# A third raw buffer for the later plain tiles, and the down projection's low parts on VectorE

### What does this kernel compute?

```python
hf = _rms(x, g_ffn[l])                      # x: 512 tokens x 1024, f32
x = x + (jax.nn.silu(hf @ w_gate[l]) * (hf @ w_up[l])) @ w_down[l]   # D_FF = 2816
return _rms(x, g_final)
```

### What was edited?

Plain tiles from `T_DVE` (the first tile of the second pair) on use the three raw buffers of the ring; high and low parts keep two buffers. The first load into `raw_c` waits for `rstd_ready`, a wait that so far stood at the first tile of the forms; the others wait for the low part three tiles back, where it was two. The low parts of the down projection's first 11 units are all made by VectorE, whole; four of them stand among VectorE's work for the last turn and the last hidden sums. TensorE and SyncE wait for VectorE's count accordingly.

```diff
-L_DN = T_DVE
+L_DN = T_ST - T_DVE + ST_TILES
...
+        def plain_raw(t):
+
+            if t < T_DVE:
+                return raw[:, t % RAW, :], raw_loaded[t % RAW]
+            return ring_raw[(t - T_DVE) % 3], ring_loaded[(t - T_DVE) % 3]
...
             def next_weights(t):
-                tile_low(sp, t - RAW)
+                if t == T_DVE:
+                    sp.wait_ge(rstd_ready, 2)
+                else:
+                    tile_low(sp, t - (RAW if t < T_DVE else 3))
...
             def load_forms(n):
-                if n == 0:
-                    sp.wait_ge(rstd_ready, 2)
-                elif n < 3:
+                if n < 3:
                     tile_low(sp, T_ST - 3 + n)
...
# GpSimd
-            for k in UNIT_POOL:
-                pool.wait_ge(w_rounded, R_DN + k - 1)
-                r, hi, lo = unit_raw[UNIT_SLOT[k]], fv(unit_hi[SPLIT_SLOT[k]]), unit_lo[SPLIT_SLOT[k]]
-                if k == 0:
-                    nc.gpsimd.tensor_tensor(lo, r, hi, ALU.subtract).then_inc(w_ready, 1)
-                    continue
-                for c, done in ((slice(WB, TILE), unit_half), (slice(0, WB), w_ready)):
-                    nc.gpsimd.tensor_tensor(lo[:, c], r[:, c], hi[:, c], ALU.subtract).then_inc(done, 1)
...
# ScalarE
             def round_weights(t, m=0, per=0):
                 slot = t % NS
-                act.wait_ge(raw_loaded[slot], 16 * (per // 2) * m + 16 * (t // 2))
+                of, loaded = plain_raw(t)
+                if t < T_DVE:
+                    act.wait_ge(loaded, 16 * (per // 2) * m + 16 * (t // 2))
+                else:
+                    n = t - T_DVE
+                    act.wait_ge(loaded, (16 * (T_DVE // 2 - 1) if n % 3 else 0) + 16 * (n // 3 + 1))
                 act.wait_ge(w_used, per * m + (t + 1 - NS))
-                nc.scalar.activation(w_hi[:, slot, :], raw[:, slot, :], ACT.Copy).then_inc(w_rounded, 1)
+                nc.scalar.activation(w_hi[:, slot, :], of, ACT.Copy).then_inc(w_rounded, 1)
...
# VectorE
+            def low_unit(k):
+
+                dve.wait_ge(w_rounded, R_DN + k - 1)
+                tt(unit_lo[SPLIT_SLOT[k]], unit_raw[UNIT_SLOT[k]], fv(unit_hi[SPLIT_SLOT[k]]), ALU.subtract
+                   ).then_inc(w_ready_dve, 1)
...
                 combine(turn, 11, g21, g21, gc, ALU.add)
                 if turn + 1 < TURNS:
                     low_weights(n + 7)
+                else:
+                    low_unit(0)
                 combine(turn, 12, g12, gd, u2_st[0][:, :], ALU.subtract)
                 dve.wait_ge(ff_silu, 2 * i + 1)
                 combine(turn, 12, a21, a21, g11, ALU.mult)
                 if turn + 1 < TURNS:
                     low_weights(n + 8)
+                else:
+                    low_unit(1)
...
             hidden_sums(PAIRS - 1)
+            low_unit(2)
+            low_unit(3)
             low_hidden(PAIRS - 1)
...
-            for k in UNIT_DVE:
-                dve.wait_ge(w_rounded, R_DN + k - 1)
...
+            for k in range(4, PAIRS):
+                low_unit(k)
```

More of the change, by code:

```diff
@@ L166, in build @@
         UNIT_SLOT = (0, 1, 2, 3, 4, 5, 6, 0, 1, 2, 6)
-        UNIT_DVE = (6, 8)
-        UNIT_POOL = tuple(k for k in range(PAIRS) if k not in UNIT_DVE)
         s1 = at("s1", o_raw, [P, 2, WB])
@@ L222, in build @@
         second_r = [at(f"second_r{k0}", o_a + 8192 * k0, [P, k1 - k0, 4, T], R) for k0, k1 in GROUPS]
+        assert (T_ST - T_DVE) % 3 == 0 and T_DVE % 2 == 0
         assert o_a + 8 * PAIRS * HALF * 4 == o_e and o_f + 2 * PAIRS * HALF * 4 == o_s
@@ L322, in build @@
         unit_loaded = [sem(f"unit_loaded{i}") for i in range(7)]
-        unit_half, w_ready_dve, p5_done, s1_ready, s5_ready = sems(
-            "unit_half w_ready_dve p5_done s1_ready s5_ready")
+        w_ready_dve, p5_done, s1_ready, s5_ready = sems("w_ready_dve p5_done s1_ready s5_ready")
         load3 = [sem(f"load3_{i}") for i in range(3)]
@@ L405, in tile_low, with unit_split @@
                 eng.wait_ge(w_ready_dve, t - T_DVE + 1)
+        def plain_raw(t):
+            if t < T_DVE:
+                return raw[:, t % RAW, :], raw_loaded[t % RAW]
+            return ring_raw[(t - T_DVE) % 3], ring_loaded[(t - T_DVE) % 3]
+        def unit_split(eng, k):
+            eng.wait_ge(w_ready_dve, L_DN + k + 1)
         def matrices_done(eng):
@@ L432, in next_weights @@
                 i, j = divmod(t - T_FF, 4)
-                sp.dma_start(raw[:, t % RAW, :].rearrange("p (b n) -> p b n", b=2),
+                to, loaded = plain_raw(t)
+                sp.dma_start(to.rearrange("p (b n) -> p b n", b=2),
                              ff_d[2 * i + j // 2, 2 * (j % 2):2 * (j % 2) + 2].rearrange("b p n -> p b n")
-                             ).then_inc(raw_loaded[t % RAW], 16)
+                             ).then_inc(loaded, 16)
             sp.dma_start(small[:, 0:C_BRE], small_d[:, 0:C_BRE]).then_inc(vec_loaded, 16)
@@ L493, in store_x1 @@
                                  ).then_inc(x1_moved, 16)
[L495 to L500, removed]
             def load_unit(k):
@@ L1038, in round_forms @@
                     act.wait_ge(w_used, T_ST - 1 + n // 2)
-                act.wait_ge(ring_loaded[n % 3], (16 * (T_ST // 2 - 1) if n % 3 else 0) + 32 * (n // 3 + 1))
+                act.wait_ge(ring_loaded[n % 3], (16 * (T_DVE // 2 - 1) if n % 3 else 0) + 16 * ((T_ST - T_DVE) // 3) + 32 * (n // 3 + 1))
                 nc.scalar.activation(ring_hi[n % 3], ring_raw[n % 3], ACT.Copy).then_inc(w_rounded, 1)
@@ L1123, in round_three @@
                 if u == 0:
-                    act.wait_ge(w_ready, L_DN + 6)
+                    unit_split(act, 5)
                 if u >= 2:
@@ L1758, in low_plain @@
                 dve.wait_ge(w_rounded, t - 1)
-                tt(w_lo[:, t % NS, :], raw[:, t % NS, :], fv(w_hi[:, t % NS, :]), ALU.subtract).then_inc(w_ready_dve, 1)
+                tt(w_lo[:, t % NS, :], plain_raw(t)[0], fv(w_hi[:, t % NS, :]), ALU.subtract).then_inc(w_ready_dve, 1)
             def low_weights(n):
@@ L1873, in low_half @@
                    ).then_inc(half_lo, 1)
-            for k in UNIT_DVE:
-                dve.wait_ge(w_rounded, R_DN + k - 1)
-                tt(unit_lo[SPLIT_SLOT[k]], unit_raw[UNIT_SLOT[k]], fv(unit_hi[SPLIT_SLOT[k]]), ALU.subtract).then_inc(w_ready_dve, 1)
+            for k in range(4, PAIRS):
+                low_unit(k)
             low_three(0)
@@ L2439, in _ @@
             for k in range(PAIRS):
[L2440 to L2445, removed]
+                pe.wait_ge(w_ready_dve, L_DN + k + 1)
                 pe.wait_ge(ff_lo, k + 2)
@@ L2451, in _ @@
                     ins.then_inc(p5_done, 1)
-                if k in UNIT_POOL[1:]:
-                    pe.wait_ge(w_ready, L_DN + UNIT_POOL.index(k) + 1)
                 for j in range(2):
```

### What does the profiler show before the change?

The page is one execution under the profiler, slowest core; times in us unless marked ns, Lnnn a source line. Parts: engine busy times, 40 slices in busy tenths (PEclk is TensorE's granted clock), DMA queues, the critical chain, the costliest instruction groups (busy, mean ns, idle before and its releaser), DMA issues.

```text
span 759.8 us, 10788 instructions
## 1 busy us (share of the span) xinstructions
PE 748.6 (99%) x4066; PEld 644.9 (85%) x4066; DVE 562.5 (74%) x870; ACT 390.1 (51%) x576; POOL 274.3 (36%) x204
## 2 busy tenths in 40 slices
PE   9999999999999999999999999999999999999997
PEld 7888877788888888888888878889999999788886
DVE  6999799785757666246666669888888888536686
ACT  6896467643636343643343434445445554434554
POOL 4457677255453536556565411110000001830000
PEclk9999999999999999999999999999999999999999
DMA  8756878167575678687777998777675565867863
GB/s 290 289 203 214 267 226 247 59 194 228 160 215 174 200 215 251 205 243 216 226 228 216 253 286 240 200 204 225 209 222 196 192 195 195 306 228 251 290 201 122
DMA packets 58339, 166.77 MB, mean 219 GB/s; under 512 B 6960, under 2 KB 9136, under 8 KB 51504
## 3 DMA queue, kind: packets, MB, share of 16 engines
q1 hardware_dynamic: 53744, 139.61, 52.8%
q0 software_dynamic: 4400, 26.22, 18.1%
q10 hardware_dynamic: 144, 0.26, 0.1%
HBM read 158.99 MB, written 59.51 MB: 288 GB/s over the span
## 4 chain that ended last, share of the span: by engine, by line
PE 89%; POOL 4%; DMA 3%; issue 2%; ACT 1%; DVE 0%; SPq 0%; POOLq 0%; ACTq 0%; DVEq 0%
PE bank L1994 23%; PE bank L1996 23%; PE bank L1995 23%; PE bank L2416 4%; PE bank L2417 4%; PE bank L2418 4%; POOL w_lo L627 3%; DMA raw<-ff_dram 1%; DMA sum_dram<-ff_dram 1%; PE bank L2046 1%; PE bank L2049 1%; PE bank L2052 1%; PE bank L2235 1%; PE bank L2127 1%; POOL sum_dram L639 1%
## 5 line engine op out<-in xcount | busy, mean ns | idle before, releaser
L726 ACT ACTIVATE w_hi<-raw 128x1024 fp32r<-128x1024 f32 x84 | 88.9, 1059 | 188.6 <-PE bank L1996 151.6
L622 POOL TENSOR_TENSOR w_lo<-raw,w_hi 128x1024 fp32r<-128x1024 f32 x50 | 120.9, 2418 | 144.5 <-ACT w_hi L726 144.5
L1994 PE MATMUL bank<-h_hi,w_hi 128*128 128x512 f32 (+1 forms) x480 | 164.6, 343 | 1.9 <-POOL w_lo L627 1.8
L1996 PE MATMUL bank<-h_hi,w_lo 128*128 128x512 f32 (+1 forms) x480 | 163.2, 340 | 0.0
L1995 PE MATMUL bank<-h_lo,w_hi 128*128 128x512 f32 (+1 forms) x480 | 163.1, 340 | 0.0
L1994 PEld LDWEIGHTS bank<-h_hi,w_hi 128*128 128x128 f32 x480 | 91.1, 190 | 12.2 <-issue 2.7
L1996 PEld LDWEIGHTS bank<-h_hi,w_lo 128*128 128x128 f32 x480 | 91.1, 190 | 10.1
L1995 PEld LDWEIGHTS bank<-h_lo,w_hi 128*128 128x128 f32 x480 | 91.1, 190 | 9.8 <-issue 0.2
L627 POOL TENSOR_TENSOR w_lo<-raw,w_hi 128x512 fp32r<-128x512 f32 x48 | 69.3, 1465 | 44.5 <-ACT w_hi L726 39.4
L1217 DVE TENSOR_TENSOR w_lo<-raw,w_hi 128x1024 fp32r<-128x1024 f32 x45 | 54.9, 1219 | 12.2 <-ACT w_hi L1118 5.4
L1040 ACT ACTIVATE w_hi<-raw 128x1024 fp32r<-128x1024 f32 x32 | 33.8, 1056 | 36.6 <-PE bank L1996 28.5
(11 more groups left out here) (366 smaller groups left out, 1885.3 us busy)
## 6 DMA issues: line engine op xcount, KB each, us to landing
raw<-w_dram SPq DMA_DIRECT2D x68, 512.0 KB, 4.0
sum_dram<-ff_dram SPq DMA_DIRECT2D x28, 512.0 KB, 6.1
mix_dram<-down_dram SPq DMA_DIRECT2D x22, 512.0 KB, 6.6
raw<-sum_dram SPq DMA_DIRECT2D x37, 256.0 KB, 3.0
raw<-ff_dram SPq DMA_DIRECT2D x16, 512.0 KB, 4.8
sum_dram<-ff_dram POOLq DMA_DIRECT2D x14, 512.0 KB, 7.3
sum_dram<-sum_dram POOLq DMA_DIRECT2D x28, 256.0 KB, 5.4
raw<-ff_dram SPq DMA_DIRECT2D x27, 256.0 KB, 2.8
```

What stands on the lines that cost most here:

```text
L622: nc.gpsimd.tensor_tensor(w_lo[:, s, :], raw[:, s, :], fv(w_hi[:, s, :]), ALU.subtract).then_inc(w_ready, 1)
L726: nc.scalar.activation(w_hi[:, slot, :], raw[:, slot, :], ACT.Copy).then_inc(w_rounded, 1)
L1994: mm(out, a[0], b[0], start=first, stop=False)
L1996: return mm(out, a[1], b[0], start=False, stop=last)
```

### How fast was the old version?

| | |
|---|---|
| time, median of 3 runs | 762.34 us (760.95 to 762.34) |
| the profiled execution: its time, its span | 761.58 us, 759.8 us |
| PE busy | 748.6 us, 99% |
| DVE busy | 562.5 us, 74% |
| ACT busy | 390.1 us, 51% |
| POOL busy | 274.3 us, 36% |
| mean granted clock of TensorE | 0.999 of full |
| chain that ended last | PE 89%, POOL 4%, DMA 3%, issue 2%, ACT 1% |
| load raw<-w_dram, 512 KB, issue to landing | 4.0 us median |
| load raw<-ff_dram, 512 KB, issue to landing | 4.8 us median |

### What was predicted before the run?

The kernel was taken as bound by TensorE, busy 99% of the span. Terms: 5.5 + 0.5 - 1.5 - 1.0 = 3.5 us, so 762.3 + 3.5 = 765.8 us; range 763.8 to 768.5 us.

### Did it help?

New time over old: 1.0069, so slower.

The changed kernel takes 767.29 us, the median of 10 runs (765.61 to 770.74); the kernel before, run beside it, takes 762.1 us (10 runs, 760.95 to 765.49). The ratio is 1.0069, with a 95% interval of 1.0049 to 1.0089: 0.7% slower, or 5.2 us. The profiled execution after took 768.1 us with a span of 766.3 us, 6.5 us more than the span before.

The account below looks back on a forecast made before the run.

Parts of the forecast that it names:

- The side: Whole kernel: slower by over 0.2%, chance 0.85; within 0.2%, chance 0.1; faster by over 0.2%, chance 0.05.
- The first stop of TensorE: At the second pair's first tile: TensorE wants it at 439.7, it is ready at 445.1, so TensorE stands about 5.5 us.
- The chain behind the landing: Second pair's first tile: rounding, silu, multiplication and low part take 4.95 us after the load lands, as before the change.
- The load: First load into the third buffer: issued at 435.3 after the reciprocal, 4.8 us to land, there at 440.1.
- I add 0.5 us of smaller waits: Second pair: 0.5 us allowed for smaller waits, with x1's stores and the next two loads issued later in the same queue.
- The second stop: A second wait of TensorE, 2 to 3 us, allowed for only in the upper end of the range.
- some 7 us later too: Second pair: the stores of x1 and the next two loads follow in the same queue, issued some 7 us later.
- The two waits that should go: TensorE's waits for a VectorE low part (1.5 us) and GpSimd's down projection low parts (1.0 us): at most 2.5 us won.
- The strongest way to the other side: Second pair: load lands in 3 us, no later wait, TensorE stands 3.7 us: 763.5 us; chance of within 0.2% 0.1.

### Why the prediction came out as it did

The prediction was 765.8 us, slower, with a range of 763.8 to 768.5; measured were 767.3 us, 5.2 us more than the kernel before. The side, and the reason for it, were right; several terms of the sum were mis-sized.

The main cause. Three buffers were meant to let loads run ahead, but the third lies on the bytes of std, and its first load must wait for VectorE's reciprocal. It left at 435.7 us in place of 426.1. Shown three ways: with that wait added alone to the kernel before, the time rose from 762.05 to 768.59 us; with std moved elsewhere and all else of the change kept, it fell to 760.2 us; and the trace has the load issued 0.03 us after the reciprocal's end.

The first stop of TensorE, at the tile of this load, was predicted at 5.5 us and was 4.7. The chain behind the landing (rounding, silu, VectorE's multiplication, low part) was taken over from the kernel before, 4.95 us, and was 4.93 (439.63 to 444.56). The load was put at 4.8 us, the median of the profile page, and took 3.9; in four other kernels with the same wait it took 3.5 to 4.5. The core's DMA engines had moved next to nothing from 429.6 to 433.6 us, while the load was held back; that this is why it was quicker was not tested by itself.

"I add 0.5 us of smaller waits" is the step that failed, and the clock is missing beside it. The stop let TensorE's clock fall to the lower of its two levels, which stretched two tiles from 10.9 to 13.6 us, and a second stop of 1.65 us followed. So 4.3 us stood where the sum had 0.5. The second stop alone had been allowed for, at 2 to 3 us, in the upper end of the range. What sets the end of the loss is neither the first stop nor the clock, but the load of the pair's third tile. It stands in SyncE's program behind the late one, two copies and eight stores of x1; it was issued 7.4 us later than before and took 0.6 us more. The prediction named the lateness ("some 7 us later too") and left its price in the 0.5 us. With the loads of the pair's second and third tile moved ahead of the stores, the second stop vanished and the kernel took 766.29 us; with 20 filler matmuls, whose results nobody uses, in the first stop of the changed kernel the clock stayed up and the time did not fall (767.95 us); with both it took 763.13 us. The fallen clock was hidden behind the late load until that load was early.

The two waits that should go. TensorE had waited 1.5 us for the low part of the pair's third tile and 1.0 us for GpSimd's low parts at the start of the down projection, and from these the prediction took 2.5 us as the most that could be won. The second went, and it was worth more than its idle time: the same matmuls before and after show 1.6 us got back there, and the low parts by VectorE alone gave 759.79 us against 762.05. With only the wait for the reciprocal added, 1.2 us came back at the same place though GpSimd still made the low parts, so its cost depends on when the other work arrives; how was not followed up. The 1.5 us did not go by virtue of the third buffer: even with std out of the way, the third tile's load started 2.9 us sooner and took 13.5 us in place of 10.2, and 0.8 us of waiting stayed. The whole change with std moved (0.998 of the time before) cannot be told from its VectorE part alone (0.9981).

That the time came out within the range owes something to errors of opposite sign: the first stop was 0.8 us shorter and the end of GpSimd's waits worth 0.6 us more than the sum had it, while the clock and the second stop took 3.8 us more. The profiled execution after was also slower than the median (768.1 against 767.3 us), so its 6.5 us are more than the 5.2 of the medians.

The strongest way to the other side, that the load lands in 3 us and nothing more follows, would by its own figures still have been 1.2 us slower. It had the landing nearly right (3.9 us) and failed on what follows.

### What carries over to other kernels?

Before adding a buffer, look up what else lives on its bytes and when that is last read: a load that gains a wait can be later than with fewer buffers, and in a program that issues its transfers in order everything behind it, here stores and two more loads, is late with it. Price such a delay at the last load that it pushes, not at the first stop: on TensorE one then reads stop plus clock plus second stop, and removing one of them alone may give nothing. A spare buffer gave little here, where the DMA engines were full: the load issued 2.9 us sooner took 3.2 us longer. And compare the starts of the same matmuls in both traces: the idle times listed as waits were somewhat less than what the waits cost.

### What was not expected of the hardware?

TensorE's clock fell in the stops of 4.3, 4.7 and 4.7 us, in which it executed nothing, and not in one of 2.9 us; it stayed at the lower level for some 5 to 6 us of matmuls and cost 2.6 to 3.0 us. A load of 512 KB took 3.9 us when it went out ahead of the copies and stores and 13.5 us among stores, copies and other loads, and the issue of four stores of 256 KB took SyncE 2.2 to 4.4 us. VectorE's sums of 128x256 took 1.4 to 1.5 us beside GpSimd's subtractions and 0.42 us without them.
